# A one-core model kernel: 129 TensorE products whose results nobody reads are left out

## The edit

All calls of `run_idle` and `tree_idle` go: 129 products with their weight loads, and the four waits of `tree_idle` (`kept` of levels 3 to 6). `turn_split` no longer gets a count, and the default of `turn_probs` is none. Nothing is added or reordered, and no other engine's stream changes. The 24 products at the kernel's start and `seed` stay.

```
-                               at(a_items[n - 2].tag, "copied") if n >= 2 else None, 6 if n == 1 else 4)
+                               at(a_items[n - 2].tag, "copied") if n >= 2 else None)
@@ hgrn
                 for it in b_items:
                     scores(it, None)
-                tree_idle(hgrn, 5, 5)
                 tree_level(hgrn, 5)
                 turn_probs(b_items[0], None)
-                tree_idle(hgrn, 6, 5)
                 turn_probs(b_items[1], None)
                 value_products(b_items[0], None)
                 tree_level(hgrn, 6)
-                tree_idle(hgrn, 7, 5)
                 tree_level(hgrn, 7)
-                tree_idle(hgrn, 8, 5)
                 tree_level(hgrn, 8)
@@ b_out
-                turn_split("mix_b", mix, at("hgrn", "normed", 0), 14, 1,
+                turn_split("mix_b", mix, at("hgrn", "normed", 0),
@@ route
                 mm.then_inc(S("route", "logits"), 1)
-                run_idle(9, 3)
@@ experts
-                            run_idle(3, 4)
+                            pass
                             pe.wait_ge(*at("moe", "gained"))
@@ behind the experts
-                run_idle(12, 2)
                 pe.wait_ge(*at("overflow"))
@@ in_2
-                run_idle(12, 2)
                 for n in range(4):
                     if n % 2 == 0:
                         pe.wait_ge(*at("norm_2", "rows", n // 2))
                     turn_pair("norm_2", rows, n, FF_TURNS[n])
-                run_idle(5, 4)
@@ ff_2
-                run_idle(20, 0)
                 for n in range(4):
                     if n % 2 == 0:
                         pe.wait_ge(*at("norm_ff", "rows", n // 2))
                     turn_pair("norm_ff", mix, n, FF_TURNS[n])
                     if n % 2:
-                        run_idle(4, 0)
+                        pass
```

## What the kernel has to compute

```
x = x + mixer(rms_norm(x)) @ w_out        # A: diff attention, B: HGRN2, C: GLA and MoBA
x = x + mlp(rms_norm(x))                  # A: dense SwiGLU, B: experts, C: relu squared
```

## Baseline

| | |
|---|---|
| median of three runs | 1807.97 us (1804.5, 1807.97, 1810.41) |
| the profiled execution | 1804.82 us |
| its span, first to last instruction | 1803.0 us |
| TensorE products, busy | 1756.3 us (97%) |
| TensorE weight loads, busy | 1437.0 us (80%) |
| VectorE, ScalarE, GpSimd busy | 1410.2, 1115.3, 133.6 us |
| HBM traffic | 525.96 MB moved, 292 GB/s on average |
| mean granted TensorE clock | 0.997 |

### One profiled run, no edit

The page is one execution under the profiler, slowest core; times in us unless marked ns, Lnnn a source line. Parts: engine busy times, 40 slices in busy tenths (PEclk is TensorE's granted clock), DMA queues, the critical chain, the costliest instruction groups (busy, mean ns, idle before and its releaser), DMA issues.

```text
span 1803.0 us, 22296 instructions
## 1 busy us (share of the span) xinstructions
PE 1756.3 (97%) x8389; PEld 1437.0 (80%) x8400; DVE 1410.2 (78%) x1217; ACT 1115.3 (62%) x1026; POOL 133.6 (7%) x162
## 2 busy tenths in 40 slices
PE   8989999999999999999999999999999989999998
PEld 6867888788768888888888888888888867878886
DVE  5567778767778888888888888888888877475556
ACT  6664444453467777777777777777777766543333
POOL 3020111022130000000000000000002010000000
PEclk9999999999999999999999999999999999999999
DMA  9637899653269999999999999999999985535550
GB/s 318 209 128 249 307 320 329 228 178 117 84 235 382 379 383 386 373 386 383 383 382 379 374 391 377 376 378 381 376 375 386 394 294 184 150 122 197 187 187 24
DMA packets 237421, 525.96 MB, mean 292 GB/s; under 512 B 17066, under 2 KB 40810, under 8 KB 237184
## 3 DMA queue, kind: packets, MB, share of 16 engines
q1 hardware_dynamic: 223376, 477.23, 73.4%
q0 software_dynamic: 13936, 47.32, 7.8%
HBM read 513.95 MB, written 10.53 MB: 291 GB/s over the span
## 4 chain that ended last, share of the span: by engine, by line
PE 90%; DVE 5%; ACT 2%; DMA 1%; issue 1%; SPq 0%; DVEq 0%; ACTq 0%
PE bank L2824 27%; PE bank L2825 27%; PE bank L2832 27%; PE bank L3280 1%; DVE w_lo L1693 1%; PE bank L2976 1%; ACT w_hi L1062 1%; DMA raw<-in_a_w_mem_kv 1%; DMA raw<-in_moe_w_down 1%; PE bank L2880 1%; PE bank L2938 1%; PE bank L2887 1%; PE bank L3639 0%; PE bank L2905 0%; PE bank L3314 0%
## 5 line engine op out<-in xcount | busy, mean ns | idle before, releaser
L1693 DVE TENSOR_TENSOR w_lo<-raw,w_hi 128x2048 fp32r<-128x2048 f32 x453 | 1040.3, 2299 | 212.5 <-ACT w_hi L1062 201.1
L1062 ACT ACTIVATE w_hi<-raw 128x2048 fp32r<-128x2048 f32 x453 | 867.4, 1916 | 471.3 <-PE bank L2825 343.8
L2824 PE MATMUL bank<-w_hi,slot_hi 128*128 128x512 f32 x896 | 355.2, 396 | 0.9 <-DVE slot_lo L2359 0.9
L2825 PE MATMUL bank<-w_hi,slot_lo 128*128 128x512 f32 x896 | 349.3, 390 | 0.0
L2824 PE MATMUL bank<-w_hi,hT_hi 128*128 128x512 f32 (+1 forms) x704 | 277.5, 395 | 7.1 <-DVE hT_lo L1758 2.5
L2825 PE MATMUL bank<-w_hi,hT_lo 128*128 128x512 f32 (+1 forms) x704 | 272.7, 388 | 0.0
L2832 PE MATMUL bank<-w_lo,slot_hi 128*128 128x512 f32 x896 | 240.7, 390 | 1.9 <-DVE w_lo L1693 1.9
L2832 PEld LDWEIGHTS bank<-w_lo,slot_hi 128*128 128x128 f32 x896 | 167.7, 188 | 39.3 <-DVE w_lo L1693 4.3
L2824 PEld LDWEIGHTS bank<-w_hi,slot_hi 128*128 128x128 f32 x896 | 168.3, 188 | 34.4 <-DVE slot_lo L2359 1.1
L2825 PEld LDWEIGHTS bank<-w_hi,slot_lo 128*128 128x128 f32 x896 | 168.4, 188 | 33.2
L2832 PE MATMUL bank<-w_lo,hT_hi 128*128 128x512 f32 (+1 forms) x704 | 173.5, 388 | 0.0
(11 more groups left out here) (430 smaller groups left out, 1442.5 us busy)
## 6 DMA issues: line engine op xcount, KB each, us to landing
raw<-in_moe_w_gate_up SPq DMA_DIRECT2D x448, 512.0 KB, 5.8
raw<-in_moe_w_down SPq DMA_DIRECT2D x224, 512.0 KB, 5.8
raw<-in_w_ff SPq DMA_DIRECT2D x64, 512.0 KB, 4.4
work<-in_w_ada POOLq DMA_DIRECT2D x48, 512.0 KB, 5.5
raw<-in_dense_w_gate_up SPq DMA_DIRECT2D x44, 512.0 KB, 5.4
raw<-in_b_w_in SPq DMA_DIRECT2D x24, 512.0 KB, 5.0
raw<-in_w_in SPq DMA_DIRECT2D x24, 512.0 KB, 4.7
raw<-in_dense_w_down SPq DMA_DIRECT2D x22, 512.0 KB, 4.7
```

The costliest lines, as they stand in the source:

```text
L1062: act.activation(w_hi[:, g % SPLIT, 0:n], raw[:, g % RING, 0:n], ACT.Copy).then_inc(R.hi, 1)
L1693: dve.tensor_tensor(w_lo[:, g % SPLIT, 0:n], raw[:, g % RING, 0:n], f32(w_hi[:, g % SPLIT, 0:n]), ALU.subtract).then_inc(R.lo, 1)
L2824: pe.matmul(out_, hi, w_hi[:, s, c:c + w], start=(start and n == 0), stop=False, skip_group_check=True)
L2825: mm = pe.matmul(out_, lo, w_hi[:, s, c:c + w], start=False, stop=False, skip_group_check=True)
```

## Measured

Run time stayed within half a per cent, up by 0.27%.

The changed kernel takes 1814.83 us (median of seven runs, 1809.03 to 1816.36), the kernel before 1807.53 in the same seven rounds. The ratio is 1.0027, 95% interval 1.0015 to 1.0040: +4.9 us by the ratio, under the 0.3% (5.4 us) that the prediction took for the least that can be told from no change, but clear of zero. The medians lie 7.3 us apart. The forecast was 1812 us, 2.8 us under this median.

The account below looks back on a forecast made before the run. TensorE, with 90% of the chain, was taken to bound the kernel. Clock losses 2.05 + 2.05 + 1.85 + 0.4 + 0.8 less 1.85 from the queue gave +5.3 us; the forecast was 1812 us, range 1806 to 1819.

Parts of the forecast that it names:

- What bounds, and what the products do: Whole kernel: TensorE carries 90% of the chain; the products keep its clock up, so removal trades queue places for low stretches.
- Theory Q: Whole kernel, tested in the experiments: the clock doesn't matter and only places in the queue count; 0 for diff.
- The queue: Places in TensorE's queue: level 8 of hgrn starts sooner, -1.5 us, and ff_2 -0.35 us; together -1.85 us.
- Diff, +0.8 us: Heads of diff: one low stretch of a little under 3.41 us over transposes and value products, +0.8 us.
- B_out +2.05: Start of b_out: a near certain clock fall slows dense products by 1.6 us, plus half of 0.9 us for transposes.
- in_2 +2.05: Start of in_2, after 8.9 us without products: a certain fall, 1.6 us on products and 0.45 us on transposes.
- ff_2 +1.85 us: Start of ff_2: a clock fall costs 1.6 us on dense products and 0.25 us on transposes.
- Route, +0.4 us: Gather of route: a low stretch lengthens it by up to 1.7 us, 0.9 us hidden in a VectorE wait; +0.4 us.
- the likeliest case: Whole kernel: the forecast itself, slower by +1 to +5.4 us, chance 0.50, own range 1809 to 1813.4 us.
- the five forecast stretches: One low-clock stretch of 3.41 us each in b_out, in_2, ff_2, route and diff.
- The point between the profile and the median: Whole kernel: 1812 us, taken between 1810.1 (sum on the profiled execution) and 1813.3 (sum on the median).
- Rival 1: Clock low longer than one stretch a gap, in diff and hgrn too: +6 on the 1812, 1818 us; chance 0.39.

Follow-up runs that it names:

- diff alone: The kernel before with only the 26 products of diff left out: 1809.06 us, ratio 1.0013.
- added_only: The kernel before with products of zeros added at its own two clock falls (dense layer, b_in), nothing removed: 1805.49 us, ratio 0.9984.
- better: The kernel before without products ahead of hgrn's levels 7 and 8, 17 for 20 in ff_2, products added where its clock fell: 1803.71 us, 0.9978.
- the last pair: The changed kernel timed again, 1812.26 us (1.0031), and the changed kernel with diff's 26 products put back, 1809.64 us (1.0008).
- turns_instead: The kernel before with two float32 transposes for each product of zeros in b_out and in_2: 1806.31 us, ratio 0.9994.
- only_in_2: The kernel before with only the 29 products of in_2 left out: 1807.70 us, ratio 1.0001.
- changed_again: The changed kernel timed once more, in a second set of rounds against the kernel before: 1812.26 us, ratio 1.0031.

## Afterwards

### Why the prediction was right

- **What bounds, and what the products do.** Right. Fewer instructions on the engine with 90% of the chain made the kernel slower, and adding some made it faster. Theory Q falls by three measurements: diff alone, the whole change, and added_only.
- **The queue.** Right in the trace: level 8 of hgrn waits 0.45 us for VectorE's queries in the changed kernel and in better. Forecast -1.5 us; the six profiles without the products ahead of levels 7 and 8 show -1.2 to -1.4 us behind level 8 (-1.2 in the profile after, whose low stretch at 456.51 cost 0.3), and the timing -0.9 with an interval of -2.7 to +0.9.
- **Diff, +0.8 us.** Mis-sized: +2.4 us alone, 4.2 us as the difference of the last pair, 2.6 us by the traces. The step that failed is that the clock falls once and comes back after 3.41 us: the three traces have 17.1, 6.8 and 10.2 us of low clock here. It did fall in each of them, in heads whose waits are 2.2 us and less. It also overlooked the memory value products and the dense work behind the last head, which stand back to back, so a low stretch there costs its full half (3.6 of the 4.9 us in the first trace).
- **B_out +2.05, in_2 +2.05, ff_2 +1.85 us.** The falls came, as forecast, in the trace after. Their net prices by the timing are +0.9, +0.2 and, against +1.5 net of the queue, +0.7 us, each with an interval of 1.6 to 2.2 us to either side; by the traces they are +1.4, +1.3 and +0.6. Two steps were off. One is that dense products would always start at 1.2 GHz, because transposes don't raise the clock. In in_2 alone it rose under them, and in the trace after the stretch of ff_2 ended at 1623.87, 0.43 us behind the start of the first product, and the place as a whole nets -0.1 us. The other is that the products always hold the clock now: in_2 goes low in five of the nine profiles that have them. The Trainium skill's page "TensorE: Matmul & The Clock Gate", Part 4 on the transposes of TensorE, says that the full clock doesn't engage for transposes. Two traces disagree: turns_instead has 1.00 from 1474 to 1484 us over transposes and waits, and in only_in_2 the clock rose to 1.00 behind nothing but a wait and transposes.
- **Route, +0.4 us.** Too small by the traces, +1.1 us: a stretch of 6.83 us covered nearly the whole gather, which took 6.0 to 6.7 us in three traces in place of 3.81.
- **The sum.** +5.3 us on the profiled execution and +4 on the median were forecast; +4.9 and, in the second set, +5.6 us by the ratio were measured. The total held by luck: diff, too small by 1.6 to 3.4 us, and route made up for the three gaps, too large by some 1 to 2 us each. The median of 1814.83 us lies in the range, but above the 1809 to 1813.4 of the likeliest case. Underneath, the time at the low clock grew by some 45 us (0.995 to 0.982 or 0.983), where the five forecast stretches make 17 us; it cost so little because much of it lies over waits and covered work (7.44 of 13.66 us busy in the stretch at 1487.34).
- **The point between the profile and the median.** The forecast was put between two bases, since executions of the kernel before may already contain falls. They do: the kernel before was at 0.992 to 0.997 in 94 executions, and the profiles in which in_2's or diff's products stand have it low there in five of nine and three of eleven. That part of the change can't be added again.
- **Rival 1** (longer stretches, in diff too) was right on the mechanism and wrong on the size: lengths of 3.4 to 13.7 us, yet +4.9 and +5.6 us in all by the two ratios, about at the 5.4 us from which it was to decide, and short of its 1818 us. The medians of the first set, 7.3 us apart, speak for it, those of the second, 3.8 us apart, against. Its sign in the prediction, low stretches in three or more heads of diff, was not met: in the trace after the first lies over the transposes and value products of one head and the score products of two, the second over the memory products and the start of a_out.

### What to carry to other kernels

On the engine that bounds, look at what its clock does behind each wait of 2 us or more before counting an instruction without a result as waste. A product of zeros ahead of a wait is free if the awaited data come later than its end, and costs time if they don't. It makes a fall rarer, not impossible. Place them by the gaps of the timeline and size them to end before the awaited work (the twenty of ff_2 ended some 0.3 us too late, by the profile of better with 17). And read a change of this kind by its ratio over many runs: a single pair of profiles, 10.7 us apart, showed twice what the timing did, and the profiles of changed_again and before only 5.1.

### What was not expected of the hardware

- Low stretches of 6.8, 10.2 and 13.7 us, that of 10.2 us over work that fills TensorE's record completely (3.41 of 3.41 us busy at 128.83, 3.42 of 3.42 at 132.24). Small products with 64 columns and transposes kept it busy there and the clock stayed at 0.50. Why it rose under transposes in one trace (1487.17) and not in another (1492.67 to 1496.3) is open.
- The same wait of 2.49 us ahead of b_in brought the clock down in three of the eleven profiles without products of zeros there, and not in the others.
- Float32 transposes of the identity held the clock in the one profile as bfloat16 products of zeros do: 1.00 through both places, 1806.31 us.
- The mean granted clock of an execution tells much of its time: 1812.1 us at 0.992, 1804.7 us at 0.997 in the same kernel.
